# A residual tail on three engines: the first expert output weighted by ScalarE and added by GpSimd, VectorE left with two passes a tile

**Trace summary.** The page is one execution under the profiler, slowest core; times in us unless marked ns, Lnnn a source line. Parts: engine busy times, 40 slices in busy tenths (PEclk is TensorE's granted clock), DMA queues, the critical chain, the costliest instruction groups (busy, mean ns, idle before and its releaser), DMA issues. The chain is left out here.

```text
span 3796.6 us, 81159 instructions
## 1 busy us (share of the span) xinstructions
PE 3235.8 (85%) x33564; PEld 2692.5 (71%) x33564; DVE 1614.2 (43%) x2606; ACT 1006.7 (27%) x2056; POOL 540.8 (14%) x551
## 2 busy tenths in 40 slices
PE   8999999888878979999998578888959995987773
PEld 6878777788766769998998467777849873544431
DVE  3155753444235642113888346556534424111113
ACT  2122311122133121011544244545422110211112
POOL 1000000000001010001232143335210000222222
PEclk9999999999999989999998689999969996999997
DMA  4236455311236342223554311111016237999997
GB/s 127 91 117 204 154 207 187 100 45 52 71 129 226 100 122 82 89 89 118 171 170 152 117 34 41 41 52 41 26 59 204 75 91 310 418 419 417 413 413 300
DMA packets 314852, 595.28 MB, mean 157 GB/s; under 512 B 56993, under 2 KB 221707, under 8 KB 285591
## 3 DMA queue, kind: packets, MB, share of 16 engines
q1 hardware_dynamic: 263348, 455.68, 33.9%
q10 hardware_dynamic: 40329, 118.90, 8.9%
q0 software_dynamic: 10928, 17.08, 1.3%
HBM read 472.36 MB, written 139.97 MB: 161 GB/s over the span
## 5 line engine op out<-in xcount | busy, mean ns | idle before, releaser
L3293 PE MATMUL ex_bank_ps<-ex_w_gate_up_sb,ex_xT_sb 128*64 128x256 f32 x2240 | 281.2, 406 | 85.3 <-DMA ex_w_gate_up_sb<-in_w_up_e 77.4
L3293 PEld LDWEIGHTS ex_bank_ps<-ex_w_gate_up_sb,ex_xT_sb 128*64 128x64 f32 x2240 | 166.3, 140 | 212.3 <-issue 118.3
L260 DVE CAST in_w_hi_sb<-in_w_sb 128x1024 fp32r<-128x1024 f32 x119 | 81.9, 688 | 548.6 <-PE in2n_bank_ps L272 268.2
L272 PE MATMUL in2n_bank_ps<-in_h_hi_sb,in_w_hi_sb 128*128 128x352 f32 (+3 forms) x696 | 224.9, 323 | 2.1 <-DVE in_h_lo_sb L401 2.1
L272 PE MATMUL in2n_bank_ps<-in_h_lo_sb,in_w_hi_sb 128*128 128x352 f32 (+3 forms) x696 | 224.2, 322 | 0.0
L272 PE MATMUL in2n_bank_ps<-in_h_hi_sb,in_w_lo_sb 128*128 128x352 f32 (+3 forms) x696 | 223.8, 322 | 0.0
L1474 PE MATMUL mix_bank_ps<-mix_y_hi_sb,mix_wb_hi_sb 128*128 128x512 f32 (+2 forms) x480 | 170.7, 356 | 55.6 <-DVE mix_y_lo_sb L1705 44.7
L3484 DVE TENSOR_TENSOR ex_hidden_sb<-ex_silu_g_sb,ex_bank_ps 128x128 f32<-128x128 f32 x70 | 20.1, 287 | 442.1 <-ACT ex_silu_g_sb L3345 442.1
L272 PE MATMUL qkv_tile_bank_ps<-in_h_hi_sb,in_w_hi_sb 128*128 128x352 f32 (+1 forms) x576 | 186.1, 323 | 8.7 <-DVE qkv_ones_r_sb L1867 7.8
L272 PE MATMUL qkv_tile_bank_ps<-in_h_lo_sb,in_w_hi_sb 128*128 128x352 f32 (+1 forms) x576 | 185.4, 322 | 0.0
L272 PE MATMUL qkv_tile_bank_ps<-in_h_hi_sb,in_w_lo_sb 128*128 128x352 f32 (+1 forms) x576 | 185.2, 322 | 0.0
(11 more groups left out here) (485 smaller groups left out, 8245.9 us busy)
## 6 DMA issues: line engine op xcount, KB each, us to landing
ex_w_gate_up_sb<-in_w_gate_e SPq DMA_DIRECT2D x70, 1024.0 KB, 21.2
ex_w_gate_up_sb<-in_w_up_e SPq DMA_DIRECT2D x70, 1024.0 KB, 29.8
ex_w_down_sb<-in_w_down_e SPq DMA_DIRECT2D x70, 1024.0 KB, 29.5
in_w_sb<-in_w_in SPq DMA_DIRECT2D x118, 512.0 KB
scr_pT<-in_o_sb ACTq DMA_DIRECT2D x65, 512.0 KB
scr_p2T<-in_o_sb ACTq DMA_DIRECT2D x52, 520.0 KB
qkv_x_sb<-scr_p2T SPq DMA_DIRECT2D x8, 1560.0 KB, 8.2
mix_gate_sb<-scr_pT SPq DMA_DIRECT2D x24, 512.0 KB, 3.5
```

Of the source, the lines that this page charges most:

```text
L260: dve.tensor_copy(self.w_hi[:, s, :, 0:width], w).then_inc(self.w_hi_rdy, 1)
L272: last = pe.matmul(self.psum(s, n)[:width, 0:m], w_[:, s, k, 0:width], h_[:, k, a:a + m], start=(k == 0 and z == 0), stop=(k == KT - 1 and ...
L3293: last = t.matmul(bank[m * BT:(m + 1) * BT, GU_B + b % 2, 0:2 * P], xT[:, s, k, at:at + BT], wgu[:, ws, :, k, m::M], start=(k == 0), stop= ...
```

**Old kernel.**

- Time before, median of 3: 3793.93 us (3792.22 to 3800.04)
- Profiled execution: 3798.37 us, span 3796.6 us
- PE busy: 3235.8 us (85%)
- DVE (VectorE) busy: 1614.2 us (43%)
- ACT (ScalarE) busy: 1006.7 us (27%)
- POOL (GpSimd) busy: 540.8 us (14%)
- Last scatter asked for, landed: 3746.51, 3752.92 us
- First tile's outputs there: 3757.84 us
- End of the last VectorE pass: about 3787.5 us

**Computes.**

```python
# h: residual; y0, y1: outputs of the token's two experts; w0, w1: their weights
h = h + w0 * y0 + w1 * y1
out = rms_norm_2(h, final_norm_g)[:, N_META:]

def rms_norm_2(x, gain):
    xf = x.astype(jnp.float32)
    y = xf * lax.rsqrt(jnp.mean(xf * xf, axis=-1, keepdims=True) + NORM_EPS)
    return (y * gain.astype(jnp.float32)).astype(x.dtype)
```

**Patch.** For each tile, the pass `res = y_back[0] * w0 + res` on VectorE is replaced by two: ScalarE multiplies `y_back[0]` by `w0` in place, and GpSimd adds the result to `res`. VectorE keeps `res = y_back[1] * w1 + res` and the scaling. In ScalarE's order the square of tile t-2 comes after the weighting of tile t; in GpSimd's, the power of tile t-2 comes after the addition of tile t. VectorE's order of the rest is as it was. GpSimd and ScalarE now wait for the loads that VectorE alone waited for.

```diff
         @block.gpsimd
...
             g.wait_ge(norm_ld, 48)
-            for t in range(OT):
+            g.wait_ge(res_ld, 16)
+
+            def first_half(t):
+                g.wait_ge(weighted, t + 1)
+                g.tensor_tensor(res[:, t, :], y_back[:, t, 0, :], res[:, t, :], ALU.add).then_inc(half_sum, 1)
+
+            def root(t):
                 g.wait_ge(ms_rdy, t + 1)
                 g.tensor_tensor(rstd[:, t:t + 1], ms[:, t:t + 1], neghalf[:, :], ALU.pow).then_inc(rstd_rdy, 1)
+
+            for t in range(OT):
+                first_half(t)
+                if t > 1:
+                    root(t - 2)
+            root(OT - 2)
+            root(OT - 1)
...
-            for t in range(OT):
+            a.wait_ge(norm_ld, 48)
+
+            def weigh(t):
+                a.wait_ge(back_ld[t], 16)
+                a.activation(y_back[:, t, 0, :], y_back[:, t, 0, :], ACT.Copy, scale=o_wt[:, t, 0:1]).then_inc(weighted, 1)
+
+            def square(t):
                 a.wait_ge(summed, t + 1)
                 a.activation(junk(t), res[:, t, :], ACT.Square, accum_out=ssq[:, t:t + 1]).then_inc(ssq_rdy, 1)
+
+            for t in range(OT):
+                weigh(t)
+                if t > 1:
+                    square(t - 2)
+            square(OT - 2)
+            square(OT - 1)
...
             def sum_up(t):
-                v.wait_ge(back_ld[t], 16)
-                v.scalar_tensor_tensor(res[:, t, :], y_back[:, t, 0, :], o_wt[:, t, 0:1], res[:, t, :], ALU.mult, ALU.add).then_inc(half_sum, 1)
                 v.wait_ge(half_sum, t + 1)
                 v.scalar_tensor_tensor(res[:, t, :], y_back[:, t, 1, :], o_wt[:, t, 1:2], res[:, t, :], ALU.mult, ALU.add).then_inc(summed, 1)
```

More of the change, by code:

```diff
@@ L3105, in expert_blocks @@
         back_ld = st.sems("y_back_loaded", OT)
+        weighted = st.sem("first_half_weighted")
         half_sum = st.sem("half_summed")
```

**Forecast.** VectorE was taken to set the end, its passes alternating with GpSimd's additions: -9.9 + 16.8 + 1.1 + 1 to 3 gives about +10 us on 3793.9 us, so 3804 us, range 3798 to 3811 us.

**Effect.** Change in run time: +0.3%.

The changed kernel takes 3804.43 us (median of 14 runs, 3795.84 to 3812.24) against 3792.73 us (14 runs) for the kernel before: a ratio of 1.003, 95% interval 1.0022 to 1.0039, so 8.3 to 14.8 us slower. The forecast was 3804 us, slower by about 10 us.

What follows compares the result with a forecast made beforehand.

Steps and rivals of the forecast that it cites:

- Exclusion, read from another stage: Tail, each tile: GpSimd's addition and VectorE's two passes exclude each other; 4.6 us plus 0.1 to 0.4, where it cost 3.77.
- eight VectorE passes gone: Tail, VectorE: one of three passes per tile is taken away, 8 x 1.24 = 9.9 us off.
- GpSimd additions: Tail, GpSimd: a 128x1024 addition per tile, priced from an earlier stage, adds 8 x 2.1 = 16.8 us.
- first weighting on ScalarE: Start of the tail: a ScalarE pass of 1.06 us per tile, exposed only once, adds 1.1 us.
- hand-overs and powers: Tail, between engines: hand-over and power cost some 0.1 to 0.4 us a tile, 1 to 3 us in the sum.
- The rival: the engines side by side: Tail: VectorE and GpSimd overlap, about 2.5 us a tile, tail some 7 us shorter, 3787 us; no separate chance stated.
- The rival of the experiments: a longer chain of waits: Tail, posed after the measurement: engines overlap, but each tile's chain crosses two more engines, one slow; no chance stated.

**Why the prediction was right.**

**Main cause.** The kernel got slower because the pass that VectorE lost came back on GpSimd as one that VectorE has to stand still for. VectorE's passes (1.24 us apart) and GpSimd's 128x1024 addition read two SBUF tiles each and run only one after the other: each addition but the first held VectorE for 2.04 us (a scaling took 3.31 us instead of 1.27), more than the 1.24 us saved. A tile went from 3.77 to 4.49 us. The seven holds cost 14.3 us, and the eight passes gone save 9.9 us. To these 4.4 us the start adds 5.0: VectorE's first pass comes 5.17 us after the data instead of 0.13, behind a ScalarE table load, a weighting and the first addition. Without the holds the 9.9 us saved would have more than paid for that start. With both of VectorE's passes reading one tile from PSUM (the second expert outputs left out of the sum), and every wait kept, a tile cost 2.83 us, the start still took 5.17 us, and the kernel took 3793.88 us, as much as the kernel before, timed beside it at 3795.09 (ratio 0.9996, interval 0.9987 to 1.0006). Spare additions on GpSimd, whose results nothing reads, put into the kernel before, stretched one VectorE pass a tile from 1.28 to 3.24 us and made the kernel slower by a factor of 1.0035 (1.0021 to 1.0049).

**Exclusion, read from another stage: right.** The prediction took the price from a stage where four VectorE passes took 8.92 us instead of 5.0 beside two GpSimd passes. It expected 2.1 + 2 x 1.24 = 4.6 us a tile and a little more; 4.49 us was measured, close to 2.04 + 2 x 1.24 = 4.52. The Trainium skill, "SBUF — State Buffer", section "Who interferes with whom", says that a VectorE instruction with two SBUF inputs contends with a GpSimd instruction that reads SBUF, and one with a single SBUF input outside the two-port modes does not. The traces agree: with one operand moved to PSUM the scaling ran in 1.27 us inside a 2.35 us addition. The Trainium skill, "SBUF — State Buffer", section "SBUF: two separate sides", says that the one that starts first gets the shared ports for the whole instruction and the other waits; here a pass was held 2.04 us by an addition that takes 2.35 us alone, so the hold was about 0.3 us shorter than the recorded duration.

**The sum.** The tail grew by 9.3 us (30.85 to 40.15, from the first tile's arrival to the end of the last VectorE pass):

| term | predicted | from the traces |
|---|---|---|
| eight VectorE passes gone | -9.9 | -9.9 (8 x 1.24) |
| GpSimd additions | +16.8 | +16.6 (2.35 for the first, 7 x 2.04) |
| first weighting on ScalarE | +1.1 | +1.16 |
| ScalarE's table load | none | +1.28 |
| hand-overs and powers | +1 to 3 | about +0.2 (what is left) |

The mechanism and the main term were right. One term was missing and one was too large, and that these two nearly cancelled is luck. So is part of how close the forecast of 3804 us came to the median of 3804.43: it was added to 3793.9 us, where more runs of the kernel before gave 3792.73, and the measured difference is known only to 8.3 to 14.8 us. The missing term is the table load of ScalarE. In the kernel before it ran at 3748.51 us while the last scatter was still under way, 9 us before the first tile; in the changed kernel the first activation of the tail waits for the first tile, and the 1.28 us load comes after that wait (3747.26 us, right behind the arrival at 3747.20). With the addition given back to VectorE and only ScalarE's weighting kept, table load and weighting are on the path at the start, the tail is 2.0 us longer than before, and a tile costs 3.72 us, no more than before.

The term that was too large is that for hand-overs and powers. The power of one column takes 1.54 us in the changed kernel, but 0.54 once VectorE reads from PSUM: for 1.0 us it waits for VectorE's pass to end. From tile to tile VectorE loses no time by it: the pass that follows still takes 1.27 us. Only the first scaling waited for its power beyond what the kernel before had, by 0.36 us.

**The rival: the engines side by side.** The prediction's other side was a tile of 2.5 us and a time of 3787 us. The exclusion refutes it for the kernel as changed. With the exclusion taken out through PSUM the tile cost 2.83 us, set by GpSimd's own 2.35 + 0.5 us, and the tail was 28.9 us, 1.9 us below that of before. So even side by side this split gained little, about 0.05% here, which the measured time does not show. The prediction's gain of some 7 us for this case was too high: GpSimd's addition takes 2.35 us by itself, not 2.1, its power comes on top, and the 5.17 us before VectorE's first pass stay.

**The rival of the experiments: a longer chain of waits.** GpSimd was busy back to back in the changed kernel (3.03 + 1.54 us a tile), and so looked like the bottleneck. But 0.7 and 1.0 us of those were waits for VectorE inside the instructions. The chain was the same in the kernel with the PSUM operands, and the time per tile fell by 37%.

**Left open.** That it is the second SBUF input of VectorE is shown for this instruction form against an addition with two SBUF inputs. GpSimd passes with one input or none were not tried. The tails come from one profiled execution of each kernel; in the stretch where the tiles follow a fixed rhythm, durations and distances repeat from tile to tile to within 0.1 us.

**What to carry to other kernels.**

Before moving a VectorE pass to GpSimd, look for a stretch of the same trace where both are busy and compare the pass's duration with its duration alone: two SBUF inputs on both sides mean that the work is not split but put in a row, at GpSimd's slower rate (here 2.04 us held against 1.24 us saved). If VectorE's pass can take an operand from PSUM, the two can run together, as here (a 1.27 us scaling inside a 2.35 us addition). When another engine's first instruction comes to stand behind a wait for data, see whether its table load went behind that wait too.

**What the runs showed of the hardware.**

- Durations on VectorE and GpSimd contain the waits for each other: the same addition is recorded with 2.35 us (VectorE idle, reading one tile from SBUF, or starting just after it) and with 3.01 to 3.10 us (behind a pass), the same scaling with 1.27 and 3.31 us. A busy engine is then not a working one: VectorE's busy time rose by 3.3 us when eight passes were taken from it.
- Where both had work, the two took turns. In the run with spare additions each of the seven additions stretched one VectorE pass, the next one to start, and no pass was held by two.
- A 128x1 power on GpSimd waits for a VectorE pass (1.5 instead of 0.54 us) but does not delay the next one: the pass that overlaps its end still takes 1.27 us.
- The part ahead of the tail ends at times that differ by 13 us between single executions of these kernels (last scatter asked for at 3736.21 to 3749.18 us), though nothing in it was changed. A tail that changes by 10 us is read from its own stretch, or from many runs.
